# The first tap of each causal convolution goes from VectorE to ScalarE

## The chip, the cores and the metric

The kernel runs on the 8 cores of one Trainium2 chip, the same program on each, with other data. The cores do not exchange anything in the stretch that is changed. The metric is the device time of the slowest core in microseconds (us). The engines are named as in the profile: PE is TensorE (PEld its weight loads), DVE is VectorE, ACT is ScalarE, POOL is GpSimd, SP is SyncE. DMA transfers are issued from SP's queue and from ACT's; an issue takes its place in ACT's line like an instruction.

## The reference

One layer of a streaming encoder: an input projection, an SSD branch (Mamba-2) with a causal depthwise convolution ahead of it, a sparse attention branch whose keys an indexer picks, an output projection and a layer norm. The change touches only the convolution:

```python
def causal_dwconv(xbc, conv_prev, conv_w, conv_b):
    L = xbc.shape[1]
    xpad = jnp.concatenate([conv_prev.astype(xbc.dtype), xbc], axis=1)
    out = conv_b + xpad[:, 0:L] * conv_w[0]
    for j in range(1, CONV_W):
        out = out + xpad[:, j:j + L] * conv_w[j]
    return jax.nn.silu(out), xpad[:, -(CONV_W - 1):]
```

`CONV_W` is 4 and there are 1536 channels. The first tap with the bias is the line that begins with `out = conv_b`; three multiply-adds follow, then a SiLU. The kernel keeps channels on the 128 partitions, so weight and bias are one number per partition.

## The kernel before

Each core computes the projections of all 2048 prompt tokens that its scan needs and of its own 256 prompt tokens and 16 sample tokens. `plan_projections` lists the work as groups: one group is 128 output columns (a block) times a cut of tokens. The cuts of the part ahead of the own tokens are 512, 512, 512 and 256 columns wide, the own cut 272 (275 with the edges that the convolution wants). `ORDER` is the order of the groups, and `schedule` walks it once for every engine with that engine's functions, so that one walk fixes the order of the instructions on PE, ACT and DVE; semaphores do the rest.

The convolution is made for 52 groups, which `convs` lists and `conv_of` numbers (n). They come in two kinds. 32 are **made**: PE projects them (24 matmuls over 8 slices of the model dimension in three parts, L635), ACT copies the result out of PSUM into a slot of `raw` (L861 to L864, or L852 to L859 for the own cut). 20 are **reloaded**: they were projected earlier, stored to memory and come back by a DMA into a slot of `raw`; ACT issues that DMA two positions ahead (`reload`, L775 to L780), and before it waits until the convolution that used the slot is finished. In the changed stretch, from about 345 to 565 us, made and reloaded groups take turns until the reloaded ones are used up, with three slots of `raw` and three of `acc` (`NRAW`, `NACC`).

For group n the walk gives: PE the matmuls (if made), then the turn of n-2 (L688, transposes of the activated group for the scan's state) and the state product of n-4 (L703); ACT the copies or the reload of a later group with the small edge copies (L790 to L795), and then the SiLU of n-1 (L925); DVE the first tap (L1020) and the three multiply-adds (L1023) of n, and then the read of the turn of n-2 (L1228 for the B blocks, L1232 with a weight for the x blocks). So the turns of two groups stand behind the matmuls of each made group on PE: its own n-2, a made one, and at the next position that of a reloaded one. The semaphore `conv` counts the steps of the convolution, `silu` the SiLUs, `turned` the turns, `evac` the copies, `raw_in` the reloads. Each x block is one run over its five cuts; POOL makes low parts of weights beside it.

## Time and profile before

| what | before |
|---|---|
| median of 3 runs (lowest, highest) | 877.25 us (875.42, 908.03) |
| profiled execution, its own time | 879.68 us |
| its span, slowest core (2) | 877.8 us |
| spans of the 8 cores | 861.1 to 877.8 us |
| PE busy | 769.4 us (88%) |
| DVE busy | 622.4 us (71%), 1013 instructions |
| ACT busy | 359.4 us (41%), 638 instructions |
| POOL busy | 199.0 us (23%) |
| L1020, first tap, DVE | 27.4 us, 52 instructions |
| L1023, multiply-adds, DVE | 106.7 us, 156 instructions |

The span is the time from the first to the last instruction of the slowest core; the execution's own time has a little more around it. Busy times of engines overlap, so they do not add up to the span, and a share is a mean over stages with different limits. PE's busy time has the granted clock in it: the same matmul takes twice as long at the lower of the clock's two levels. In a row that lists instructions in order, the first number is the start in us from the beginning of the span, the second the time that it took; merged rows end with their count, and idle time ahead of a row stands in brackets with what ended it.

### The profile page before, as it was taken

The numbers are of one execution on the slowest core, as the hardware profiler recorded it, in microseconds if no ns is written. First come the engines' busy times: TensorE is split into PE (matmuls) and PEld (weight loads), VectorE is DVE, ScalarE is ACT, GpSimd is POOL, SyncE is SP. The second block draws the span as 40 slices with busy tenths as digits, with TensorE's granted clock in tenths as the row PEclk, the third lists the DMA queues.
The fourth block names the chain that finished last, engine by engine and source line by source line (L and its number), as shares of the span: only waits on it lengthen the run. The fifth ranks groups of instructions, "written<-read, shape, count | busy, mean of one in ns | idle before, by whom it ended". The sixth has DMA issues, their size and how long they took to land. (4 is left out here: it accounts for less than half of the span.)

```text
span 877.8 us, 12040 instructions; the slowest of 8 cores (861.1 to 877.8 us)
## 1 busy us (share of the span) xinstructions
PE 769.4 (88%) x4664; PEld 668.1 (76%) x4664; DVE 622.4 (71%) x1013; ACT 359.4 (41%) x638; POOL 199.0 (23%) x140
## 2 busy tenths in 40 slices
PE   4658998999997998788898999899995999999793
PEld 4436677999886897676777888798885778778793
DVE  2666767899999999968869745444556767675454
ACT  3223554256365622423323222454227555565322
POOL 5420004100353156201011000086642300004002
PEclk9787999999999999799999999999898999999997
DMA  8820011211232237101201000185244000022631
GB/s 234 263 69 14 13 35 53 105 47 59 94 113 91 91 101 207 43 19 55 67 14 61 14 25 25 33 281 192 74 164 171 24 1 13 13 96 60 214 115 52
DMA packets 38393, 74.86 MB, mean 85 GB/s; under 512 B 6080, under 2 KB 16992, under 8 KB 36544
## 3 DMA queue, kind: packets, MB, share of 16 engines
q1 hardware_dynamic: 22928, 51.20, 18.7%
q10 hardware_dynamic: 15408, 22.89, 7.9%
q8 instruction: 37, 0.61, 0.3%
q14 instruction: 20, 0.16, 0.1%
HBM read 59.54 MB, written 14.54 MB: 84 GB/s over the span
## 5 line engine op out<-in xcount | busy, mean ns | idle before, releaser
L635 PE MATMUL PS<-x_xh,w_wh 128*128 128x512 f32 (+3 forms) x416 | 160.3, 385 | 17.0 <-DVE index_qs L1002 8.5
L635 PE MATMUL PS<-x_xh,w_wl 128*128 128x512 f32 (+3 forms) x416 | 156.8, 377 | 0.0
L635 PE MATMUL PS<-x_xl,w_wh 128*128 128x512 f32 (+3 forms) x416 | 156.5, 376 | 0.0
L950 POOL TENSOR_TENSOR w_wl<-w_raw_w_raw,w_wh 128x512 fp32r<-128x512 f32 (+1 forms) x54 | 86.4, 1610 | 145.5 <-ACT w_wh L730 143.2
L1023 DVE SCALAR_TENSOR_TENSOR state_acc<-raw_raw,all_par,state_acc 128x512 f32<-128x512 f32 (+2 forms) x156 | 106.7, 684 | 5.5
L635 PEld LDWEIGHTS PS<-x_xh,w_wh 128*128 128x128 f32 (+1 forms) x416 | 81.3, 195 | 31.8 <-ACT index_qs L815 8.7
L1082 DVE TENSOR_SCALAR_CACHE_REDUCE spare_spare<-index_S,all_few 128x2048 bf16<-128x2048 f32 (+1 forms) x66 | 99.3, 1542 | 0.0
L635 PEld LDWEIGHTS PS<-x_xl,w_wh 128*128 128x128 f32 (+1 forms) x416 | 80.7, 194 | 15.0 <-issue 1.1
L635 PEld LDWEIGHTS PS<-x_xh,w_wl 128*128 128x128 f32 (+1 forms) x416 | 81.3, 195 | 13.9 <-issue 0.8
L883 ACT ACTIVATE PS<-index_S,all_few 128x1920 f32<-128x1920 f32 (+1 forms) x33 | 61.6, 1867 | 58.8 <-DVE all_few L1091 41.9
L948 POOL CAST w_wh<-w_raw_w_raw 128x512 fp32r<-128x512 f32 x28 | 21.6, 770 | 221.4 <-DMA w_raw_w_raw<-in_w_cols 221.4
L1757 POOL TENSOR_TENSOR w_wl<-w_raw_w_raw,w_wh 128x512 fp32r<-128x512 f32 x32 | 45.3, 1436 | 115.2 <-ACT w_wh L1644 115.1
L635 PE MATMUL PS<-own_xo_h,w_wh 128*128 128x272 f32 (+2 forms) x200 | 60.2, 301 | 11.1 <-POOL w_wl L950 11.1
L1068 DVE SCALAR_TENSOR_TENSOR index_S<-index_relu,all_wi,index_S 128x512 f32<-128x512 f32 (+2 forms) x70 | 46.8, 707 | 24.6 <-ACT index_relu L876 23.6
L2231 DVE TENSOR_TENSOR low_slots_ptl<-PS,top_slots_pth 128x512 fp32r<-128x512 f32 x62 | 41.7, 687 | 30.7 <-ACT top_slots_pth L2163 30.7
L1020 DVE TENSOR_SCALAR state_acc<-raw_raw,all_par 128x512 f32<-128x512 f32 (+2 forms) x52 | 27.4, 526 | 49.7 <-ACT raw_raw L864 42.0
L635 PE MATMUL PS<-own_xo_h,w_wl 128*128 128x272 f32 (+2 forms) x200 | 58.8, 294 | 0.0
L635 PE MATMUL PS<-own_xo_l,w_wh 128*128 128x272 f32 (+2 forms) x200 | 58.7, 293 | 0.0
L876 ACT ACTIVATE index_relu<-PS 128x512 f32<-128x512 f32 (+2 forms) x70 | 36.6, 543 | 54.0 <-PE PS L667 39.1
L2163 ACT CAST top_slots_pth<-PS 128x512 fp32r<-128x512 f32 x62 | 35.3, 585 | 39.0 <-PE PS L2121 37.0
L635 PEld LDWEIGHTS PS<-own_xo_h,w_wh 128*128 128x128 f32 (+1 forms) x200 | 38.4, 192 | 12.8 <-POOL w_wl L950 12.1
L1467 PE MATMUL PS<-own_xo_h,w_wh 128*128 128x272 f32 x128 | 40.1, 313 | 0.5 <-POOL w_wl L1757 0.5
(350 smaller groups left out, 1862.6 us busy)
## 6 DMA issues: line engine op xcount, KB each, us to landing
w_raw_w_raw<-in_w_cols SPq DMA_DIRECT2D x52, 256.0 KB, 3.9
w_raw_w_raw<-in_w_cols SPq DMA_DIRECT2D x16, 512.0 KB, 4.4
out_raw_raw<-in_w_out SPq DMA_DIRECT2D x8, 1024.0 KB, 6.8
x_raw_x_raw<-in_x_T ACTq DMA_DIRECT2D x2, 2048.0 KB, 14.8
raw_sp<-staged_st ACTq DMA_DIRECT2D x12, 256.0 KB, 2.2
raw_raw<-raw_sp ACTq DMA_DIRECT2D x8, 257.5 KB, 2.7
x_raw_x_raw<-in_x_T SPq DMA_DIRECT2D x1, 2048.0 KB, 18.7
v_sp<-staged_st ACTq DMA_DIRECT2D x8, 256.0 KB, 2.0
```

The costliest lines, as they stand in the source:

```text
L635: last = mm(PS[0:cols, i % 4, 0:w], weight(a, slot)[:, kt, 0:cols], x_of_tokens(x, kt, c0, w), start=(kt == 0 and n == 0), stop=(kt == KT ...
L876: ac(relu[0:SROWS[j], k % 2, 0:w], PS[0:SROWS[j], (4, 5, 7)[n % 3], 0:w], ACT.Relu).then_inc(relu_done, 1)
L883: ac(PS[:, 4:8, :].rearrange("p a c -> p (a c)")[:, 0:SEL[0][1]], codes, ACT.Sign, scale=-1.0, bias=cand[:, 0:1], accum_out=count[:, 0:1]) ...
L950: gp.tensor_tensor(weight(1, slot)[:, kk, 0:cols], raw_part, high_part, ALU.subtract).then_inc(w_lo, 1)
L1020: v.tensor_scalar(dst, src[:, 0:W], wgt[0], b.par[:, f, 7:8], ALU.mult, ALU.add).then_inc(conv, 1)
L1023: v.scalar_tensor_tensor(dst, src[:, j:j + W], wgt[j], dst, ALU.mult, ALU.add).then_inc(conv, 1)
L1068: ins_ = v.scalar_tensor_tensor(to, src, by, to, ALU.mult, ALU.add)
L1082: v.tensor_scalar(spare[0:SROWS[j], j - 1, 0:SEL[j][1]], code_view(j, n), cand[0:SROWS[j], j:j + 1], None, ALU.is_ge, ALU.add, accum_out=c ...
L1467: last = mm(to, (wh, wl)[a][:, k % NSW, kt, :], (xo_h, xo_l)[q][:, kt, PRE - XO:], start=(kt == 0 and n == 0), stop=(kt == KT - 1 and n == 2))
L1757: gp.tensor_tensor(wl[:, s, kk, :], w_raw[:, s, kk, :], wh[:, s, kk, :], ALU.subtract).then_inc(w_lo, 1)
L2163: nc.scalar.copy(pt[0][:, s].rearrange("p h c -> p (h c)"), PS[:, PT_BANK[c % 3], :]).then_inc(pt_hi, 1)
L2231: v.tensor_tensor(pt[1][:, s].rearrange("p h c -> p (h c)"), PS[:, PT_BANK[c % 3], :], pt[0][:, s].rearrange("p h c -> p (h c)"), ALU.subt ...
```

## The change

ACT makes the first tap with the bias, as an ACTIVATE with the function Identity whose scale and bias are the per-partition weight and bias, right behind its own copy of the group or, for a reloaded group, behind the reload that it issues and the edge copies. It writes `acc`. The first two groups (n = 0 and 1) keep the tap on DVE. The waits that the tap needs go with it to ACT: for the raw data, for the edges and for a free slot of `acc` (the turn or the SiLU of n-3). DVE waits for the tap instead. `conv` counts three steps a group in place of four.

```diff
--- before.py
+++ after.py
@@ -379,6 +379,7 @@
         padded, zeroed, coded, counted, chosen = sem("padded"), sem("zeroed"), sem("coded"), sem("counted"), sem("chosen")
         cand_ready, hit_ready, summed = sem("cand_ready"), sem("hit_ready"), sem("summed")
         pre_a, pre_v, suffix, weighed = sem("pre_a"), sem("pre_v"), sem("suffix"), sem("weighed")
+        tapped_early, tapped, FROM_TAP = sem("tapped_early"), sem("tapped"), 2
         conv, silu, tail_used = sem("conv"), sem("silu"), sem("tail_used")
         raw_in, ends_made = [sem(f"raw_in{i}") for i in range(NRAW)], sem("ends_made")
         turned, xw_ready, stated, s_out, last_st = (sem("turned"), sem("xw_ready"), sem("stated"), sem("s_out"),
@@ -761,6 +762,28 @@
                     act.wait_ge(chosen, CHOSEN - 5 * (NSEL - 1 - j))
                     act.dma_start(b.masks[0:SROWS[j], S_OFF[j]:S_OFF[j] + SEL[j][1]], mask_at(j)).then_inc(mask_st, 16)
 
+                def first_tap(i):
+
+                    n, W = conv_of[i], out_width(i)
+                    f = conv_row(GROUPS[i][1], GROUPS[i][2])
+                    if n < FROM_TAP:
+                        return
+                    if n == FROM_TAP:
+                        act.wait_ge(chosen, CHOSEN)
+                    if i < NMADE:
+                        act.wait_ge(evac, i + 1)
+                    else:
+                        act.wait_ge(raw_in[n % NRAW], 16 * n_back(i))
+                        act.wait_ge(ends_made, len([j for j in back[:back_of[i] + 1] if is_own(j) or GROUPS[j][3] == 0]))
+                    if n >= NACC:
+                        old = convs[n - NACC]
+                        if old in pre_of:
+                            act.wait_ge(turned, pre_of[old] + 1)
+                        else:
+                            act.wait_ge(silu, n - NACC + 1)
+                    ac(acc[:, n % NACC, 0:W], raw[:, n % NRAW, 0:W], ACT.Identity, scale=b.par[:, f, 3:4],
+                       bias=b.par[:, f, 7:8]).then_inc(tapped, 1)
+
                 def reload(m):
 
                     i = back[m]
@@ -769,7 +792,7 @@
                     if m == 0:
                         for s in range(NST):
                             act.wait_ge(st_out[s], 16 * b_out[s])
-                    wait(act, conv, 4 * (n - NRAW + 1))
+                    wait(act, conv, 3 * (n - NRAW + 1))
                     slot, arrived = raw[:, n % NRAW, :], raw_in[n % NRAW]
                     if is_own(i):
                         act.dma_start(slot[:, 0:OWN + 3], b.raw_sp[k, :, PRE - 3:SEQ]).then_inc(arrived, 16)
@@ -798,6 +821,7 @@
                     blk, kind, k, c0, w = GROUPS[i]
                     if blk is None:
                         ends_of(i)
+                        first_tap(i)
                         return
                     if i == last_raw + 2:
                         reload(0)
@@ -840,7 +864,7 @@
                         n = conv_of[i]
                         f = conv_row(kind, k)
                         slot = raw[:, n % NRAW, :]
-                        wait(act, conv, 4 * (n - NRAW + 1))
+                        wait(act, conv, 3 * (n - NRAW + 1))
                         if n == 0:
                             act.wait_ge(acc_done, NU)
                             act.wait_ge(par_in, 16)
@@ -862,6 +886,7 @@
                             act.wait_ge(tail_used, len([j for j in convs[:n + 1] if j < NMADE and not is_own(j)]))
                             cp(b.tail[:, k % 2, :], src[:, w - 3:w])
                             cp(slot[:, 3:3 + w], src).then_inc(evac, 1)
+                        first_tap(i)
 
                 def unit(n, j, c0, w, h):
                     if h == 0:
@@ -919,7 +944,7 @@
 
                 def silu_of(i):
                     n = conv_of[i]
-                    act.wait_ge(conv, 4 * (n + 1))
+                    act.wait_ge(conv, 3 * (n + 1))
                     if i == convs[0]:
                         act.wait_ge(mask_st, 16 * NSEL)
                     ac(silu_target(i), acc[:, n % NACC, 0:out_width(i)], ACT.Silu).then_inc(silu, 1)
@@ -1005,21 +1030,16 @@
                         n, W = conv_of[i], out_width(i)
                         f = conv_row(kind, k)
                         src, dst = raw[:, n % NRAW, :], acc[:, n % NACC, 0:W]
-                        if i < NMADE:
+                        wgt = [b.par[:, f, 3 + j:4 + j] for j in range(4)]
+                        if n < FROM_TAP:
                             dve.wait_ge(evac, i + 1)
+                            v.tensor_scalar(dst, src[:, 0:W], wgt[0], b.par[:, f, 7:8], ALU.mult, ALU.add
+                                            ).then_inc(tapped_early, 1)
+                            dve.wait_ge(tapped_early, n + 1)
                         else:
-                            dve.wait_ge(raw_in[n % NRAW], 16 * n_back(i))
-                            dve.wait_ge(ends_made, len([j for j in back[:back_of[i] + 1] if is_own(j) or GROUPS[j][3] == 0]))
-                        if n >= NACC:
-                            old = convs[n - NACC]
-                            if old in pre_of:
-                                dve.wait_ge(turned, pre_of[old] + 1)
-                            else:
-                                dve.wait_ge(silu, n - NACC + 1)
-                        wgt = [b.par[:, f, 3 + j:4 + j] for j in range(4)]
-                        v.tensor_scalar(dst, src[:, 0:W], wgt[0], b.par[:, f, 7:8], ALU.mult, ALU.add).then_inc(conv, 1)
+                            dve.wait_ge(tapped, n - FROM_TAP + 1)
                         for j in range(1, 4):
-                            dve.wait_ge(conv, 4 * n + j)
+                            wait(dve, conv, 3 * n + j - 1)
                             v.scalar_tensor_tensor(dst, src[:, j:j + W], wgt[j], dst, ALU.mult, ALU.add
                                                    ).then_inc(conv, 1)
 
```

The places at which the order of instructions changes are the same for all groups of a kind. The first is ACT, around a made group of 512 columns (n = 14), the reloaded one behind it (n = 15); `raw_raw` is a slot of `raw`, `state_acc` a slot of `acc`. Before:

```order
L861 COPY raw_raw<-all_few 128x3
L863 COPY all_few<-PS 128x3
L864 COPY raw_raw<-PS 128x512
L925 ACTIVATE state_acc<-state_acc 128x512
L780 DMA raw_raw<-raw_sp 128x259
L925 ACTIVATE state_acc<-state_acc 128x512
```

The copy out of PSUM is followed by the SiLU of the reloaded group before it, the issue of a later reload by the SiLU of the made group. The same place with the change:

```order
L885 COPY raw_raw<-all_few 128x3
L887 COPY all_few<-PS 128x3
L888 COPY raw_raw<-PS 128x512
L784 ACTIVATE state_acc<-raw_raw,all_par 128x512
L950 ACTIVATE state_acc<-state_acc 128x512
L803 DMA raw_raw<-raw_sp 128x259
L784 ACTIVATE state_acc<-raw_raw,all_par 128x512
L950 ACTIVATE state_acc<-state_acc 128x512
```

A tap (L784) stands between the copy and the SiLU, and another between the issue and the next SiLU. The second place is DVE over the groups n = 14 to 16; `state_b_tok` and `xw_xw` are the reads of turns. Before:

```order
L1020 TENSOR_SCALAR state_acc<-raw_raw,all_par 128x512
L1023 SCALAR_TENSOR_TENSOR state_acc<-raw_raw,all_par,state_acc 128x512 x3
L1020 TENSOR_SCALAR state_acc<-raw_raw,all_par 128x512
L1023 SCALAR_TENSOR_TENSOR state_acc<-raw_raw,all_par,state_acc 128x512 x3
L1228 COPY state_b_tok<-PS 128x4x128
L1020 TENSOR_SCALAR state_acc<-raw_raw,all_par 128x512
L1023 SCALAR_TENSOR_TENSOR state_acc<-raw_raw,all_par,state_acc 128x512 x3
L1232 TENSOR_TENSOR xw_xw<-PS,all_wgt 128x512
```

Each set of three multiply-adds has its tap ahead of it. With the change:

```order
L1043 SCALAR_TENSOR_TENSOR state_acc<-raw_raw,all_par,state_acc 128x512 x6
L1248 COPY state_b_tok<-PS 128x4x128
L1043 SCALAR_TENSOR_TENSOR state_acc<-raw_raw,all_par,state_acc 128x512 x3
L1252 TENSOR_TENSOR xw_xw<-PS,all_wgt 128x512
L1043 SCALAR_TENSOR_TENSOR state_acc<-raw_raw,all_par,state_acc 128x256 x3
```

The taps are gone from DVE's line; the six multiply-adds in one row are those of two groups, and the last row belongs to the group that follows (n = 17). PE's, POOL's and SP's lines are the same as before.

## Rows read from the trace of the kernel before

**Rows 1.** Waits, 345 to 565 us: who waited for whom, total us, times, longest.

```profile
DVE state_acc L1020 <- ACT raw_raw L864: 42.0, 16, 4.6
...
PE PS L688 <- ACT state_acc L925: 19.0, 15, 3.3
```

**Rows 2.** Groups by line and shape, 345 to 565 us: busy us, mean ns, idle ahead.

```profile
L925 ACT ACTIVATE state_acc<-state_acc 128x512 f32<-128x512 f32 x30 | 19.1, 636 | 36.8 <-DVE state_acc L1023 34.3 <-DVE state_acc L1020 2.5
...
L925 ACT ACTIVATE state_acc<-state_acc 128x256 f32<-128x256 f32 x10 | 4.3, 427 | 0.0
```

**Rows 3.** The same view, ACT, 850 to 878 us (L2359 scale, L2353 bias per partition).

```profile
L2359 ACT ACTIVATE out_hid<-out_hid,out_rstd 16x1024 f32<-16x1024 f32 x1 | 1.1, 1148 | 0.0
...
L2353 ACT ACTIVATE out_rstd<-out_mv,all_few 128x3 f32<-128x3 f32 x1 | 0.3, 296 | 1.1 <-DVE out_mv L2402 1.1
L2355 ACT ACTIVATE out_rstd<-out_rstd 128x3 f32<-128x3 f32 x1 | 0.2, 204 | 0.0
```

**Rows 4.** Instructions in order, ACT: start us, us, what, [idle before <-releaser].

```profile
488.62 0.59 ACT L864 COPY raw_raw<-PS 128x512 f32<-128x512 f32 x1
489.09 0.64 ACT L925 ACTIVATE state_acc<-state_acc 128x512 f32<-128x512 f32 x1
```

**Rows 5.** The same view, DVE, the tap behind that copy.

```profile
489.24 0.55 DVE L1020 TENSOR_SCALAR state_acc<-raw_raw,all_par 128x512 f32<-128x512 f32 x1 [2.19 <-ACT raw_raw L864]
```

**Rows 6.** The same view, PE, turns whose SiLU follows a copy.

```profile
378.36 0.99 PE L688 MATMUL PS<-all_ident,state_acc 128*128 128x128 f32 x4 [2.47 <-ACT state_acc L925]
...
408.47 0.66 PE L688 MATMUL PS<-all_ident,state_acc 128*128 128x128 f32 x4 [1.05 <-ACT state_acc L925]
...
423.51 0.44 PE L688 MATMUL PS<-all_ident,state_acc 128*128 128x128 f32 x2
...
489.79 0.66 PE L688 MATMUL PS<-all_ident,state_acc 128*128 128x128 f32 x4 [1.06 <-ACT state_acc L925]
```

**Rows 7.** The same view, DVE, multiply-adds of four groups, 421 to 436 us.

```profile
423.76 2.33 DVE L1023 SCALAR_TENSOR_TENSOR state_acc<-raw_raw,all_par,state_acc 128x512 f32<-128x512 f32 x3
...
427.42 1.59 DVE L1023 SCALAR_TENSOR_TENSOR state_acc<-raw_raw,all_par,state_acc 128x275 f32<-128x275 f32 x3
...
429.70 1.53 DVE L1023 SCALAR_TENSOR_TENSOR state_acc<-raw_raw,all_par,state_acc 128x256 f32<-128x256 f32 x3
...
432.50 2.32 DVE L1023 SCALAR_TENSOR_TENSOR state_acc<-raw_raw,all_par,state_acc 128x512 f32<-128x512 f32 x3
```

**Rows 8.** The same view, ACT, 421 to 436 us: reload issue, SiLUs, small copy.

```profile
426.12 0.33 ACTq L778 DMA_DIRECT2D raw_raw<-raw_sp  x1
...
426.77 0.63 ACT L925 ACTIVATE state_acc<-state_acc 128x512 f32<-128x512 f32 x1
...
431.63 0.19 ACT L790 COPY raw_raw<-all_few 128x3 f32<-128x3 f32 x1 [2.15 <-DVE state_acc L1023]
...
434.85 0.63 ACT L925 ACTIVATE state_acc<-state_acc 128x512 f32<-128x512 f32 x1 [2.10 <-DVE state_acc L1023]
```

**Rows 9.** The same view, PE, turns behind the short groups and the row after one.

```profile
399.44 1.12 PE L688 MATMUL PS<-all_ident,state_acc 128*128 128x128 f32 x4 [2.01 <-ACT state_acc L925]
...
435.54 0.66 PE L688 MATMUL PS<-all_ident,state_acc 128*128 128x128 f32 x4 [2.01 <-ACT state_acc L925]
443.11 0.61 PE L703 MATMUL PS<-xw_xw,state_b_tok 128*128 128x128 f32 x4
...
473.64 0.66 PE L688 MATMUL PS<-all_ident,state_acc 128*128 128x128 f32 x4 [1.33 <-ACT state_acc L925]
```

**Rows 10.** Stretches: length, busy us (count) of PE PEld DVE ACT POOL, PEclk, DMA.

```profile
437.00:440.00 3.00, 3.00 (x9) 2.32 (x8) 2.93 (x4) 1.48 (x3) 2.13 (x2) 0.50 0.30 88
476.00:479.00 3.00, 3.00 (x15) 2.50 (x14) 2.93 (x3) 0.76 (x2) 3.00 (x2) 1.00 0.25 80
```

**Rows 11.** Instructions in order, PE of core 5, the turn that answers 399.44.

```profile
395.28 0.66 PE L688 MATMUL PS<-all_ident,state_acc 128*128 128x128 f32 x4 [2.02 <-ACT state_acc L925]
401.26 0.61 PE L703 MATMUL PS<-xw_xw,state_b_tok 128*128 128x128 f32 x4
```

## The prediction

> **What bounds the kernel now.** The profiled execution took 879.68 us, 1.9 us more than its span of 877.8 us and 2.4 us above the median of the runs shown, 877.25 us. The change touches only the stretch from 345 to 565 us, so I began with the waits of that stretch [rows 1]. TensorE stands still for 19.0 us there, in 15 pieces, always before a turn (L688) and always for ScalarE's SiLU (L925). VectorE stands still for 42.0 us before its first taps, because ScalarE's copy out of PSUM has not come. A stretch in which VectorE waits 42 us for ScalarE is not held by VectorE alone. Next I looked at what stands on TensorE's path. It makes a group of projections, turns the group before the last, turns the reloaded group, and goes on. The second turn needs a SiLU, and that SiLU stands in ScalarE's queue behind the copy of the group that TensorE has just finished. So from the end of a made group to TensorE's restart the path runs through ScalarE: copy, SiLU, turn. At 488.62 the copy begins, at 489.09 the SiLU, 0.12 us before the copy ends [rows 4]; TensorE restarts at 489.79, after 1.06 us of idleness. There are six such waits of 1.05 to 1.06 us; the first and the last are in [rows 6].
>
> **The change, part by part.** It takes 50 first taps from VectorE and gives them to ScalarE (two of 52 stay). Nothing is moved past SP's or POOL's queue, and no DMA is added; the ACT queue's reloads keep their places.
>
> *The price of a tap on ScalarE.* The trace has no ACTIVATE with both a scale and a bias per partition. Without either, 512 columns take 0.636 us and 256 take 0.427 us [rows 2], so 0.418 us for 512 more and 1.054 us for 1024. With a scale per partition, 1024 columns take 1.148 us, 0.094 more; with a bias per partition, three columns take 0.296 us where a bare one takes 0.204 us, 0.092 more [rows 3]. Both together: 0.636 + 0.186 = 0.82 us for 512 columns, and 0.62 us for 256 and 275. The ends are 0.64 us (operands free) and 0.83 us. I take 0.82, since each operand has its own row and nothing in the rows lets one hide the other.
>
> *Where TensorE waits for the SiLU behind a copy.* The tap needs the whole copy, so it begins 0.03 us behind the copy's end, as VectorE's does (489.24, the copy ending at 489.21 [rows 4, 5]), and the SiLU begins 0.12 us ahead of the tap's end: 489.21 + 0.03 + 0.82 - 0.12 = 489.94 in place of 489.09, **0.85 us later**, and so does the turn. With a tap of 0.64 us it is 0.67. This holds at the six waits of 1.05 us, at 378.36 (2.47 us), where a table load and a SiLU follow a copy in the same way, and where a SiLU of 256 columns releases a turn with no idle time to see, the row at 423.51 being one of four of that kind, each behind a group's matmuls, a turn and a state product [rows 6]. The made groups of the last two blocks have no reloaded group between them; there the SiLU is a whole group ahead of its turn, and that group's matmuls hide the tap.
>
> *Where VectorE sets the end.* Behind three of those four, at the short groups, TensorE waits for a SiLU that waits for VectorE: 2.01 us at 399.44 and 435.54, 1.33 us at 473.64 [rows 9]. I followed one of these stretches from 423 us. The multiply-adds (STT) of the first group begin 0.03 + 0.82 + 0.03 = 0.88 us after its copy, now 0.03 + 0.55 + 0.03 = 0.61, so +0.27 on the row of 423.76 [rows 5, 7]. The reload's issue at 426.12 waits for them, and behind it come three small copies and a tap of 0.62 us, which begins 0.13 us behind the old place of the SiLU: 426.77 + 0.27 + 0.13 + 0.62 = 427.79. The next multiply-adds stand at 427.82, now 427.42, +0.40. That SiLU, the copy behind it and the copy's own tap come 0.27 + 0.63 = 0.90 us later, but VectorE has one tap less to do, and for the multiply-adds of 429.70 the two about cancel: +0.0. They end 1.53 us on, at 431.23; behind them stand the reload's issue (0.33 and the step to the next, 0.40 with its start), a small copy (0.19) and a tap (0.88 with its start and the step to VectorE), so 432.70 in place of 432.50, +0.20 [rows 7, 8]. So the SiLU of 434.85 and the turn of 435.54 come 0.2 us later than now, although the turns before them came 0.85 later: 0.65 of the 0.85 is given back, and the 2.01 us wait shrinks to about 1.3.
>
> Path without the clock: 6 + 1 waits of 0.85 us, one of the four short ones that nothing follows (0.85), three at 0.2: 5.95 + 0.85 + 0.6 = **+7.4 us**.
>
> *The clock.* From a 2.01 us wait at 435.54 to the next row at 443.11 are 7.57 us, and the granted clock in 437 to 440 is 0.50, the lower level of 1.2 GHz. Behind 473.64, with 1.33 us, it is 1.00 in 476 to 479 [rows 9, 10]. The same work on core 5, where the clock stayed up behind a wait of 2.02 us, took 5.98 us [rows 11]. So a spell at the lower level costs 1.6 us. The two waits of 2.01 us shrink to 1.3, beside the 1.33 us that left the clock up: -3.2 us. The six of 1.05 grow to 1.90 us, nearer to 2.01 than to 1.33. Not all of them will fall, as core 5 shows; I take four and a half of six, +7.2 us, with none and six as ends. Clock together: +4.0 us.
>
> Sum: 7.4 + 4.0 = +11.4 us, 877.25 + 11.4 = **889 us**.
>
> A rule speaks against the change outright. The Trainium skill, "ScalarE: Activation LUTs", Rules for kernel authors, puts adds and multiplies on VectorE and not on ScalarE. The trace agrees: 0.55 us on VectorE at 489.24, 0.82 by my price on ScalarE. Charged to each of 50 taps as a pure difference, the rule would give about 50 x 0.27 = 13.5 us, an estimate near my sum by another road, which the places above do not support: most taps are hidden.
>
> **The rivals.**
>
> *Tap on the path, clock stays up (25%).* The new waits of 1.9 us leave TensorE at the upper level, as the 1.33 us one did and as core 5 did once at 2.02. 7.4 - 3.2 = +4.2: 881 us.
>
> *VectorE's relief decides (10%), the other side.* Four taps go from VectorE between 423 and 436 us, some 1.9 us (0.55 for 512 columns, a little less for the others). If VectorE holds the end there, the waits of 2.01, 2.01 and 1.33 us shrink by 1.9, 1.9 and 1.33, with the two spells of 1.6: -8.3 us. With a tap of 0.64 us, eight places cost 8 x 0.67 = 5.4: -2.9, 874 us. It decides if ScalarE has each tap ready before VectorE ends the group before. For it: VectorE's taps do follow each other without idleness there. Against it: the order puts the tap of a reloaded group behind a reload that itself waits for VectorE's last multiply-add, so VectorE pays issue and tap again. The Trainium skill, "Perfetto Trace Analysis", Optimizing Scalar/DVE Operations, is on this rival's side: it sees sense in moving work to Scalar when VectorE is saturated. By that rule this rival would be the result; the 42.0 us in [rows 1] say that VectorE is not saturated where TensorE waits.
>
> *All of it goes wrong together through one mechanism (15%).* The ACT queue becomes the stretch's bound: reloads, taps and copies in one line keep the 2.01 us waits as they are. Nothing is given back (3 x 0.65 = 2.0), the two old spells remain, and all six new ones come: 7.4 + 2.0 + 9.6 = +19.0, 896 us. The point is a tap that costs clearly more than 0.83 us, or reloads that arrive after their tap is due.
>
> *As forecast (50%)*: 884 us (tap 0.64, three spells: 8 x 0.67 + 0.3 - 3.2 + 4.8) to 891 (six spells).
>
> **How the numbers follow.** The likeliest case gives 889. For 8 in 10 I leave out the gain (10%) and the upper part of the queue-bound case: 879 to 896, which also holds the ends of the tap's price. Against 877.25 us, 2%, about what a measurement of this kernel can tell from no change, is 17.5 us: below 859.7 or above 894.8. No case reaches the lower bound, 0.02 for what I do not see. Above it lies most of the queue-bound case: 0.12. The rest, 0.86, stays within.
>
> **What would show it.** Right: the new ACTIVATE on state_acc with 512 columns at about 0.82 us, 30 of them; TensorE's waits before L688's counterpart 1.9 us where they are 1.05, at six places, and four near 0.85 that are hardly visible now; those of 2.01 us down to 1.3; the granted clock at 0.50 behind most of the 1.9 us waits; VectorE busy some 26 us less with no gain in the span. Wrong: a tap near 0.64 us, or one that begins before the copy ends; waits of 1.05 us unchanged; short-group waits that vanish, which would make VectorE the bound there and the third case right; a clock at 1.00 throughout, which takes 7 us off the sum; or waits outside 345 to 565 us that differ at all.

## The result, and the profile after

The changed kernel takes **890.59 us** in the median of 4 runs (886.54 to 906.55). Against the kernel before, run beside it, the ratio is **1.0145, 95% interval [1.01, 1.0191]**: 8.8 to 16.8 us slower on 877 us. A second measurement of the same kernel gave 888.83 us and 1.0126 [1.0093, 1.0159]. The medians of before beside them, 891.46 and 878.34 us, hold runs in which one half of the chip ran at a lower clock; the ratios leave such runs out. The profiled execution took 889.6 us, its span on the slowest core (0) 887.8.

Waits of the changed kernel, 345 to 565 us (who waited for whom, total us, times, longest):

```profile
DVE state_acc L1043 <- ACT state_acc L784: 81.4, 39, 6.1
...
PEld PS L689 <- ACT state_acc L950: 31.6, 19, 4.2
PE PS L689 <- ACT state_acc L950: 27.3, 17, 3.8
ACT state_acc L784 <- DVE state_acc L1043: 23.0, 11, 2.8
```

The third row answers to the lower one of [rows 1]: TensorE stood still for 19.0 us before turns (core 2), now for 27.3 (core 0). VectorE's waits have changed their name, from the copy to the tap, and grew from 42.0 to 81.4 us. Over the whole span VectorE is 594.8 us busy (622.4 before) and ScalarE 394.9 (359.4): the work moved, and the end came later.

The price of the tap, ScalarE by line and shape in the same stretch (busy us, mean ns, idle ahead):

```profile
L784 ACT ACTIVATE state_acc<-raw_raw,all_par 128x512 f32<-128x512 f32 x30 | 24.4, 815 | 15.5 <-DVE state_acc L1043 14.5
...
L784 ACT ACTIVATE state_acc<-raw_raw,all_par 128x256 f32<-128x256 f32 x10 | 6.0, 601 | 10.1 <-DVE state_acc L1043 8.4 <-PE PS L689 1.4
L784 ACT ACTIVATE state_acc<-raw_raw,all_par 128x275 f32<-128x275 f32 x9 | 5.6, 617 | 0.5
```

One of the six places, ScalarE of core 0 in order (start us, us): copy, tap, SiLU, where [rows 4] had copy and SiLU alone.

```profile
413.10 0.59 ACT L888 COPY raw_raw<-PS 128x512 f32<-128x512 f32 x1
413.73 0.82 ACT L784 ACTIVATE state_acc<-raw_raw,all_par 128x512 f32<-128x512 f32 x1
414.45 0.61 ACT L950 ACTIVATE state_acc<-state_acc 128x512 f32<-128x512 f32 x1
```

The tap begins 0.04 us behind the copy's end (413.69), the SiLU 0.10 us ahead of the tap's end. TensorE of the same core (idle time ahead in brackets); the rows answer to [rows 6] and [rows 9]:

```profile
376.88 0.66 PE L689 MATMUL PS<-all_ident,state_acc 128*128 128x128 f32 x4 [3.31 <-ACT state_acc L950]
...
385.14 0.44 PE L689 MATMUL PS<-all_ident,state_acc 128*128 128x128 f32 x2 [0.79 <-ACT state_acc L950]
...
405.05 0.66 PE L689 MATMUL PS<-all_ident,state_acc 128*128 128x128 f32 x4 [1.89 <-ACT state_acc L950]
...
412.62 0.60 PE L689 MATMUL PS<-all_ident,state_acc 128*128 128x128 f32 x4
415.11 0.66 PE L689 MATMUL PS<-all_ident,state_acc 128*128 128x128 f32 x4 [1.90 <-ACT state_acc L950]
...
436.40 0.66 PE L689 MATMUL PS<-all_ident,state_acc 128*128 128x128 f32 x4 [1.39 <-ACT state_acc L950]
```

2.47 us became 3.31, 1.05 became 1.89 and 1.90, the turn that waited for nothing visible waits 0.79, and 2.01 became 1.39. Behind the wait at 405.05 the next turn comes 7.57 us later; where the clock stays up (core 1) that step takes 5.98. Granted clock (PEclk, the third number from the end) behind three of the 1.9 us waits:

```profile
407.00:410.00 3.00, 3.00 (x10) 2.35 (x10) 1.76 (x3) 1.34 (x2) 0.00 (x0) 0.65 0.15 44
417.00:420.00 3.00, 3.00 (x10) 2.34 (x9) 1.93 (x5) 1.12 (x2) 0.00 (x0) 0.61 0.19 47
447.00:450.00 3.00, 3.00 (x15) 2.47 (x14) 1.94 (x3) 1.34 (x2) 0.00 (x0) 1.00 0.17 44
```

**A yardstick for the rest.** Every core runs 40 turns in this stretch (transposes with more than 0.3 us between them count as two), in the same order in both kernels. From the start of the third turn to that of the last I call the stretch. Its median over the 8 cores was 188.1 us before and is 197.3 (197.2 in the second profile): **+9.2 us**; the means are 187.5 and 197.4. What lies ahead (mean 372.1 and 370.7 us) and behind (312.2 and 313.1) did not grow with it, but differs from core to core by 6 to 11 us, which is why the slowest core's time tells less than the stretch. From the slowest core of the profile before (core 2) to that of the profile after (core 0) the span grows by 10.0 us: 8.1 of them lie in the stretch, 1.9 outside it and within that spread.

A *spell* is a time behind a wait in which the granted clock is at the lower of its two levels, 1.2 GHz. Each step between two turns takes the same time on all cores to within 0.05 us, or a whole spell more, some 1.6 us (behind the 4th turn also 1.3 or 2.6 to 2.8). So the stretch splits into two parts. The *path* is what the steps take with the clock up: the sum of the least times of each step, less 1.6 us for each of the two steps in which all cores had a spell (behind the 12th and the 26th turn). It is 183.2 before and 191.1 after, **+7.9 us of path**. The *clock* is the mean of the spells over the cores: 4.1 us before (behind the 4th, 9th and 17th turn) and 6.0 in both profiles after, **+1.9 us of clock**. Together they give the 9.9 us between the means, to 0.1 us.

### The profile page after: what moved, and what is told of

Its sections match the earlier page's. It is cut to its first block and busy times, and to the rows that moved or that the text cites. A ratio compares the mean times of both kernels' runs of the same rounds, so it can differ in the third digit from the quotient of the medians.

```text
span 887.8 us, 12091 instructions; the slowest of 8 cores (874.2 to 887.8 us)
## 1 busy us (share of the span) xinstructions
PE 771.5 (87%) x4664; PEld 670.1 (75%) x4664; DVE 594.8 (67%) x963; ACT 394.9 (44%) x688; POOL 202.6 (23%) x140
## 5 line engine op out<-in xcount | busy, mean ns | idle before, releaser
L1043 DVE SCALAR_TENSOR_TENSOR state_acc<-raw_raw,all_par,state_acc 128x512 f32<-128x512 f32 (+2 forms) x156 | 109.5, 702 | 89.1 <-ACT state_acc L784 82.8
L975 POOL TENSOR_TENSOR w_wl<-w_raw_w_raw,w_wh 128x512 fp32r<-128x512 f32 (+1 forms) x54 | 83.2, 1551 | 149.6 <-ACT w_wh L731 147.4
L636 PEld LDWEIGHTS PS<-x_xh,w_wh 128*128 128x128 f32 (+1 forms) x416 | 81.7, 196 | 28.1 <-issue 11.4
L636 PEld LDWEIGHTS PS<-x_xh,w_wl 128*128 128x128 f32 (+1 forms) x416 | 81.4, 196 | 14.1 <-issue 0.8
L973 POOL CAST w_wh<-w_raw_w_raw 128x512 fp32r<-128x512 f32 x28 | 28.2, 1009 | 215.3 <-DMA w_raw_w_raw<-in_w_cols 215.3
L784 ACT ACTIVATE state_acc<-raw_raw,all_par 128x512 f32<-128x512 f32 (+2 forms) x50 | 36.6, 732 | 26.1 <-DVE state_acc L1043 23.0
L689 PE MATMUL PS<-all_ident,state_acc 128*128 128x128 f32 x140 | 23.1, 282 | 27.5 <-ACT state_acc L950 27.3
```

What stands on the lines that cost most here:

```text
L636: last = mm(PS[0:cols, i % 4, 0:w], weight(a, slot)[:, kt, 0:cols], x_of_tokens(x, kt, c0, w), start=(kt == 0 and n == 0), stop=(kt == KT ...
L784: ac(acc[:, n % NACC, 0:W], raw[:, n % NRAW, 0:W], ACT.Identity, scale=b.par[:, f, 3:4], bias=b.par[:, f, 7:8]).then_inc(tapped, 1)
L975: gp.tensor_tensor(weight(1, slot)[:, kk, 0:cols], raw_part, high_part, ALU.subtract).then_inc(w_lo, 1)
L1043: v.scalar_tensor_tensor(dst, src[:, j:j + W], wgt[j], dst, ALU.mult, ALU.add).then_inc(conv, 1)
```

## The experiments

Spells are counted by core: six turns on 8 cores make 48 (the changed kernel: 96, two profiles). The six are the turns that waited 1.05 us before, the 10th, 12th, 18th, 20th, 26th and 28th; the 9th, 17th and 25th stand behind the short groups.

| kernel | stretch, median us | ratio to before | spells behind the six turns |
|---|---|---|---|
| before | 188.1 | 1 | 0 of 48 |
| the change | 197.3, 197.2 | 1.0145, 1.0126 | 48 of 96 |
| tap behind the SiLU | 194.4 | 1.0156 [1.0091, 1.0221] | 3 of 48 |
| tap without operands | 188.0 | 1.0021 [1.0005, 1.0037] | 0 of 48 |
| waits filled | 191.6 | 1.0031 [1.0011, 1.0052] | 0 of 48 |
| earlier wait filled | 197.3 | none | 21 of 48 |
| made groups only | 202.6 | none | 39 of 48 |
| reloaded groups only | 186.2 | 0.9994 [0.9971, 1.0017] | 0 of 48 |
| before, waits filled | 183.9 | 0.9977 [0.9961, 0.9992] | 0 of 48 |
| before, SiLU first | 177.2 | 0.99 [0.9872, 0.9928] | 0 of 48 |
| reloaded tap early | 180.2 | none | 0 of 48 |
| SiLU first, reloaded tap early | 168.7 | 0.9824 [0.9797, 0.9851] | 0 of 48 |
| SiLU first, all taps | 170.5 | none | 0 of 48 |

"None" stands where no ratio was formed. The three kernels with the SiLU first run some turns without idleness between them; there the turns are told apart by counting their transposes. The last column leaves out spells behind other turns, the 4th, 9th and 17th above all; the text names them where they count.

### Where the loss sits: the change again, and its clock taken out

> The changed kernel once more, beside the kernel before on the same chip, as the mark for the others of this group. Path theory (the SiLU that TensorE waits for now stands behind the tap, 0.85 us later at each place): 888 to 892 us, 12 to 13 us above before, with six waits of 1.90 us between 400 and 500 us. The two rivals, that the clock's spells are most of the loss and that VectorE's waits for taps are, expect the same time here.

Measured: 888.83 us, 1.0126 [1.0093, 1.0159]; the waits of 1.90 us are there. It serves as the mark.

```diff
                 def turn(i):
                     n, w = conv_of[i], GROUPS[i][4]
-                    pe.wait_ge(silu, n + 1)
                     wait(pe, xw_ready, pre_of[i] - 1)
+                    if n in (5, 13, 15, 23, 25, 33, 35):
+                        for _ in range(6):
+                            mm(PS[:, 4 + pre_of[i] % 2, :], xo_h[:, 0, 0:P], xh[:, 0, 0:512], start=True, stop=True)
+                    pe.wait_ge(silu, n + 1)
```

> The changed kernel with six more matmuls of 512 columns (some 1.3 us together) on TensorE ahead of the wait for the SiLU, at the first turn and at the six places of 1.90 us; they write the PSUM bank that the turn then overwrites. The order on ScalarE and VectorE is untouched, and the matmuls end before the SiLU does. Path theory: the turns start when they did, the idle time in front of them is 0.6 us in place of 1.9, no spell at the lower clock follows, and what comes back is the spells alone, 3 to 4 us: 886 to 888. Clock theory, spells as most of the 12 us: 879 to 882. VectorE theory: no difference, 890.

TensorE of core 0, the two places of 405.05 and 415.11 above (L691 the fill, L694 the turns), and the granted clock behind the first:

```profile
403.34 1.64 PE L691 MATMUL PS<-x_xh,own_xo_h 128*128 128x512 f32 x6
405.48 0.66 PE L694 MATMUL PS<-all_ident,state_acc 128*128 128x128 f32 x4 [0.50 <-ACT state_acc L955]
...
411.48 0.60 PE L694 MATMUL PS<-all_ident,state_acc 128*128 128x128 f32 x4
411.83 1.63 PE L691 MATMUL PS<-x_xh,own_xo_h 128*128 128x512 f32 x6
413.98 0.66 PE L694 MATMUL PS<-all_ident,state_acc 128*128 128x128 f32 x4 [0.51 <-ACT state_acc L955]
```

```profile
407.00:410.00 3.00, 3.00 (x15) 2.47 (x14) 1.63 (x3) 1.34 (x2) 0.00 (x0) 1.00 0.15 44
```

The step from turn to turn is 6.00 us, not 7.57, and the clock 1.00. The stretch falls by 5.6 us to 191.6, all of it spells (one core keeps one, behind the 4th turn). The path stays to 0.3 us (191.4 by the least times): with this order of the two waits a turn that waits for its SiLU starts 0.09 us later, filled or not. The time, 881.08 us, lies in the span that I had given to the clock theory, which says that spells are most of the loss, and 5 us below that of the path theory. But the spells are not most of the loss, because the kernel before has spells too, and the next run takes those away.

### The same fill in the kernel before

```diff
+                    if n in (5, 11, 21):
+                        for _ in range(6):
+                            mm(PS[:, 4 + pre_of[i] % 2, :], xo_h[:, 0, 0:P], xh[:, 0, 0:512], start=True, stop=True)
```

> The kernel before, with six more matmuls of 512 columns on TensorE ahead of the three turns that now wait 2.47, 2.01 and 2.01 us, into the PSUM bank that the turn overwrites. Clock as a cost of its own (1.6 us behind nearly each of these waits): the stretch from the third turn to the last falls from 188.1 to 183.2 us, the kernel to about 873. Rival, that VectorE is behind in these places and would take the time back: the next waits grow, and the stretch stays at 187 to 188, the kernel at 877.

TensorE of core 0, the place of the 2.01 us wait:

```profile
392.93 1.64 PE L691 MATMUL PS<-x_xh,own_xo_h 128*128 128x512 f32 x6
395.13 0.66 PE L694 MATMUL PS<-all_ident,state_acc 128*128 128x128 f32 x4 [0.56 <-ACT state_acc L955]
```

The stretch takes 183.9 us on every core (183.9 to 184.0): the spells are gone, and only the 0.09 us at each wait, some 0.6 us together, come on top. The kernel gains less, 0.9977 [0.9961, 0.9992], some 2 us where I had expected 4; why the slowest core passes on only half is open. With both kernels filled the change costs 191.6 - 183.9 = **7.7 us, the path alone**; with the spells of both it costs 9.2. By these medians the clock's part of the loss is 1.5 us.

### The tap's operands

```diff
-                    ac(acc[:, n % NACC, 0:W], raw[:, n % NRAW, 0:W], ACT.Identity, scale=b.par[:, f, 3:4],
-                       bias=b.par[:, f, 7:8]).then_inc(tapped, 1)
+                    ac(acc[:, n % NACC, 0:W], raw[:, n % NRAW, 0:W], ACT.Identity).then_inc(tapped, 1)
```

> The changed kernel with the tap's ACTIVATE as a bare Identity: the weight and the bias of the first tap are left out of the computation, nothing else. Path theory: the tap takes 0.63 to 0.65 us for 512 columns in place of 0.815, the six waits come to 1.72 to 1.73 us, and with eight places of 0.17 us the time falls by about 1.4 us, to 889. Clock theory: what decides is whether a wait of 1.72 us still leads to a spell; if it does not, 3.7 us more come back, 885. VectorE theory: its own waits for the tap get 0.17 us shorter at each of 50 groups, at most 8 us, 882 to 886.

The kernel leaves out the weight and the bias of the first tap. By line and shape (core 3), and TensorE of core 0 at the same two places:

```profile
L786 ACT ACTIVATE state_acc<-raw_raw 128x512 f32<-128x512 f32 x30 | 18.9, 631 | 15.4 <-DVE state_acc L1054 14.5
```

```profile
401.75 0.66 PE L691 MATMUL PS<-all_ident,state_acc 128*128 128x128 f32 x4 [1.71 <-ACT state_acc L951]
...
407.73 0.60 PE L691 MATMUL PS<-all_ident,state_acc 128*128 128x128 f32 x4
410.04 0.66 PE L691 MATMUL PS<-all_ident,state_acc 128*128 128x128 f32 x4 [1.71 <-ACT state_acc L951]
```

815 - 631 = 184 ns for two operands. The Trainium skill, "ScalarE: Activation LUTs", What ACT_TABLE_LOAD costs, gives some 93 ns for each pointer operand, and the run agrees. The waits are 1.70 to 1.71 us, as expected, and no core has a spell behind any of them: 0.19 us less, here and at most of the neighbouring waits, is the difference between none of 48 and half. The time fell by 9.6 us (888.83 to 879.27), more than any of the theories had: the path by 3.3 us (191.15 to 187.86), since the shorter tap counts not at eight places but at most steps of the short groups as well, and the spells from 6.0 us to 0.7.

### The tap on the other side of the SiLU

```diff
-                        first_tap(i)
+                        late.append(i)
...
                     ac(silu_target(i), acc[:, n % NACC, 0:out_width(i)], ACT.Silu).then_inc(silu, 1)
+                    while late and conv_of[late[0]] <= n + 1:
+                        first_tap(late.pop(0))
```

> The changed kernel, but on ScalarE the tap of group n stands behind the SiLU of group n-1, not ahead of it. Path theory: the six waits of 1.90 us go back to 1.05 to 1.2, and the wait at the first turn from 3.31 to about 2.5, about 5.9 us back; the multiply-adds begin about 0.6 us later, so the waits behind the short groups grow from 1.3 to 2 or 3 us and take 2 to 4 us of it again: 885 to 888. Clock theory (spells at the lower clock behind waits near 1.9 us are most of the loss): with 1.1 us waits no spells there, so 880 to 882. VectorE theory (what costs is that the multiply-adds wait for the tap): they wait longer than in the changed kernel, so 891 or more.

TensorE of core 0 behind the short groups:

```profile
401.63 0.66 PE L691 MATMUL PS<-all_ident,state_acc 128*128 128x128 f32 x4 [2.40 <-ACT state_acc L954]
...
410.19 0.66 PE L691 MATMUL PS<-all_ident,state_acc 128*128 128x128 f32 x4 [1.98 <-ACT state_acc L954]
```

The first wait is back at 2.47 us. Of the 48 waits at the six turns 30 are back at 1.05 and seven, all at the 12th turn, at 1.29, so it is the tap's place ahead of the SiLU that had made them longer. The other eleven, at the 10th, 18th and 26th turn as in the second row above, are 1.98 us: there the SiLU now waits for VectorE, which gets its taps later. The short groups take back all of the gain and not 2 to 4 us: TensorE waits 2.40 us behind them (1.39 in the change), and the path is 191.3 us, as in the change. The stretch gains 2.8 us, by fewer spells; the time, 892.99 us, does not tell it from the change. So the path theory had the waits, and its time, 885 to 888, was missed.

### Made and reloaded groups apart

```diff
+        ON_ACT = [n for n, i in enumerate(convs) if i >= NMADE]
...
-                    if n < FROM_TAP:
+                    if n not in ON_ACT:
                         return
```

> Half the change: only the 20 reloaded groups have their tap on ScalarE, the made groups keep theirs on VectorE, so no tap stands between a copy out of PSUM and the SiLU behind it. Stretch from the third turn to the last, which took 188.1 us before and 197.2 with the change. Path theory: all of the loss sits at the made groups' copies; the waits of 1.05 us and of 2.47 us stay as before, the four places with a wait near 0.79 us show none, and the stretch takes 187 to 189 us, the kernel 876 to 879. Rival, a ScalarE queue that is too long as a whole: 20 of 50 taps cost two fifths, about 3.7 us more than before in the stretch, some 881.

> The other half of the change: only made groups have their tap on ScalarE, behind their copy; the reloaded ones keep theirs on VectorE. Path theory: the whole loss is here. The waits of 1.90 us at six places, 3.31 at the first turn and some 0.8 us at four short places are all there, the path is 7 to 9 us longer than before, and with spells at the lower clock behind the waits of 1.90 us the stretch from the third turn to the last takes 194 to 198 us (before 188.1, whole change 197.2), the kernel 884 to 889. Rival, that the loss is spread over all taps: 30 of 50, about 193.6, kernel 883 or less.

The second has `n >= FROM_TAP and i < NMADE` in the first line. Reloaded groups alone, TensorE of core 0, the 7th and the 9th turn:

```profile
383.76 0.66 PE L691 MATMUL PS<-all_ident,state_acc 128*128 128x128 f32 x4 [1.32 <-ACT state_acc L952]
...
391.60 0.66 PE L691 MATMUL PS<-all_ident,state_acc 128*128 128x128 f32 x4 [1.39 <-ACT state_acc L952]
```

The stretch takes 186.2 us, with the waits at 1.05, 2.47 and, behind the short groups, 1.39, no place of 0.79, and a time equal to before: the path theory, 0.8 us under its range. But its gain of 1.9 us on the kernel before is not path. The path is 184.5 us, 1.3 more than before, because the waits ahead of the one that shrank grew by more (0.64 to 1.3 us in the row of 383.76); what fell is the spells, from 4.1 to 0.9 us, since none follows the wait that went from 2.01 to 1.39. Made groups alone: 202.6 us, 5 more than the whole change and above the 194 to 198 expected. TensorE of core 0 there:

```profile
394.17 0.66 PE L691 MATMUL PS<-all_ident,state_acc 128*128 128x128 f32 x4 [1.95 <-ACT state_acc L952]
...
401.75 0.61 PE L706 MATMUL PS<-xw_xw,state_b_tok 128*128 128x128 f32 x4
404.25 0.66 PE L691 MATMUL PS<-all_ident,state_acc 128*128 128x128 f32 x4 [1.89 <-ACT state_acc L952]
...
411.81 0.60 PE L691 MATMUL PS<-all_ident,state_acc 128*128 128x128 f32 x4
414.31 0.66 PE L691 MATMUL PS<-all_ident,state_acc 128*128 128x128 f32 x4 [1.90 <-ACT state_acc L952]
```

Its path is 190.0 us, 1.1 below the change's; so by themselves the made groups' taps cost 6.8 us of path and the reloaded ones' 1.3, together about the 7.9 of the change. What it has more of is spells: 39 of 48 behind waits of 1.89 and 1.90 us that are no longer than those of the change, where 48 of 96 have one. The difference sits at the 10th, 18th and 20th turn (24 of 24 and 12 of 48). What differs ahead of them is the wait of the 9th turn and the 17th: 1.95 us here, with a spell behind it in 11 of 16 cases, and 1.39 there, with none of 32. The time is 891.65 us. So the reloaded groups' taps shortened that wait and saved the spells behind it; that they also saved those behind the next turns is a guess, which the next run puts to the test.

### Does the earlier wait decide?

The fill of above, at n = 13 and 31 alone.

> The changed kernel with six more matmuls of 512 columns ahead of only two turns: the one that waits 1.90 us first after the short groups (tenth turn) and the one that waits 1.31 us (twenty-fifth). The turns right behind those two in the line of waits, the twelfth and the twenty-sixth, keep their waits of 1.90 us unfilled; in the changed kernel each of these two was followed by a spell of 1.6 us on 8 of 8 cores, in both profiles. Theory of the wait alone (its length decides whether a spell follows): both places keep their spells on nearly all cores, at the tenth turn they go from some 4 of 8 to none, and the stretch from the third turn to the last falls by 0.8 us from 197.2. Theory of the line of waits (idleness of TensorE shortly before counts too, so that the same 1.90 us does no harm behind a busy stretch): at the twelfth and the twenty-sixth turn the spells go on most cores although their waits are as long as ever, and the stretch falls by 2.5 to 4 us to 193.5 to 194.7.

TensorE of core 4, the 10th turn filled and the 12th behind it; then the 25th filled and the 26th; and the granted clock behind the 12th and the 26th:

```profile
394.93 0.66 PE L694 MATMUL PS<-all_ident,state_acc 128*128 128x128 f32 x4 [0.50 <-ACT state_acc L955]
...
400.92 0.60 PE L694 MATMUL PS<-all_ident,state_acc 128*128 128x128 f32 x4
403.50 0.63 PE L694 MATMUL PS<-all_ident,state_acc 128*128 128x128 f32 x4 [1.99 <-ACT state_acc L955]
...
470.62 0.76 PE L694 MATMUL PS<-all_ident,state_acc 128*128 128x128 f32 x4 [1.98 <-ACT state_acc L955]
471.16 1.91 PE L709 MATMUL PS<-xw_xw,state_b_tok 128*128 128x128 f32 x8
```

```profile
405.00:408.00 3.00, 3.00 (x15) 2.48 (x14) 1.93 (x5) 1.12 (x2) 0.00 (x0) 1.00 0.18 47
473.00:476.00 3.00, 3.00 (x12) 2.43 (x11) 2.29 (x4) 1.13 (x2) 0.00 (x0) 0.77 0.15 44
```

Half and half. Behind the 12th turn 3 of 8 cores have a spell, where it was 16 of 16, with a wait that is even 0.09 us longer; that speaks against the wait alone. Behind the 26th all 8 have one still, although the wait ahead is gone; that speaks against the line of waits. And behind the 18th and the 20th, which nothing touched but the waits' 0.09 us, 5 of 8 have one where 2 of 16 had. The stretch stays at 197.3 us; the profiled execution took 884.2 us. So neither the length of the wait nor the wait just ahead says which 1.9 us wait is followed by a spell; that stays open.

### Versions that beat both kernels

If the SiLU behind a copy is what TensorE waits for, it can go ahead of the copy, with no tap moved at all:

```diff
+        SILU_FIRST = [n for n, i in enumerate(convs) if i < NMADE and n > 3 and convs[n - 1] >= NMADE and GROUPS[i][4] == 512]
...
+                    if conv_of.get(i) in SILU_FIRST:
+                        silu_of(convs[conv_of[i] - 1], True)
                     act.wait_ge(proj, i + 1)
```

> The kernel before with one other order on ScalarE: at made groups of 512 columns the SiLU of the reloaded group ahead stands before the copy out of PSUM, not behind it; all taps stay on VectorE. Path theory (the place of that SiLU behind the copy makes the six waits of 1.05 us): they vanish or fall under 0.3 us, at least 5 us back, the stretch from the third turn to the last takes 180 to 184 us in place of 188.1, the kernel 869 to 873. Rival, that VectorE's five and a half us of tap and multiply-adds a pair of groups, with its reads, set the pace as soon as that SiLU is out of the way: new waits for VectorE of 0.5 to 1 us, the stretch at 185 to 188, the kernel 874 to 877.

ScalarE of core 0, and the turn that waits for it on TensorE:

```profile
403.72 0.63 ACT L957 ACTIVATE state_acc<-state_acc 128x512 f32<-128x512 f32 x1 [1.82 <-DVE state_acc L1060]
404.25 0.18 ACT L890 COPY raw_raw<-all_few 128x3 f32<-128x3 f32 x1
```

```profile
404.43 0.63 PE L692 MATMUL PS<-all_ident,state_acc 128*128 128x128 f32 x4 [0.62 <-ACT state_acc L957]
```

The path theory holds, with more than its 180 to 184 us: 177.2 us, 870.82 us, ratio 0.99. Of the 10.0 us between the means some 6.7 are path and 3.3 are spells: behind the waits of 2.01 us, which stay, 6 of 16 cores have one, where it was 14 of 16. The SiLU now waits for VectorE's multiply-adds, and the wait here is 0.62 us, where VectorE is the next limit. So taking work off VectorE should pay now. The reloaded groups' tap can go to ScalarE ahead of the reload's issue, which waits for VectorE:

```diff
                         ends_of(i)
                         first_tap(i)
+                        if back_of[i] + 1 < len(back):
+                            reload(back_of[i] + 1)
```

The two lines are taken out further up; `ON_ACT` is the reloaded groups' list of above.

> The same order of that SiLU, and in addition the 20 reloaded groups have their tap on ScalarE, ahead of the issue of the next reload and not behind it; the made groups keep theirs on VectorE. Path theory: no tap stands between a copy and a SiLU that TensorE waits for, VectorE has one tap in two less, so the waits of 1.05 us go and no VectorE wait takes their place: the stretch from the third turn to the last takes 178 to 182 us, the kernel 866 to 871. Rival, that a tap on ScalarE costs time wherever it stands: 187 us or more, 877 or more.

```profile
397.09 0.59 ACT L893 COPY raw_raw<-PS 128x512 f32<-128x512 f32 x1
397.57 0.83 ACT L787 ACTIVATE state_acc<-raw_raw,all_par 128x512 f32<-128x512 f32 x1
...
403.09 0.63 ACT L957 ACTIVATE state_acc<-state_acc 128x512 f32<-128x512 f32 x1 [1.43 <-DVE state_acc L1060]
```

```profile
403.81 0.63 PE L692 MATMUL PS<-all_ident,state_acc 128*128 128x128 f32 x4 [0.23 <-ACT state_acc L957]
```

The tap runs in the time in which ScalarE waited for VectorE, the SiLU comes earlier, and the wait is 0.23 us. **864.59 us, ratio 0.9824 [0.9797, 0.9851]**, the best version of the study; the stretch is 168.7 us, 9 below what I had expected at the lowest. No wait of the stretch has a spell behind it any more, so 4.1 of the 19.4 us are clock. To split its gain:

> Only the 20 reloaded groups have their tap on ScalarE, ahead of the issue of the next reload; the SiLU stays behind the copy, as before. It splits the gain of the version with both (stretch 168.7 us against 188.1 before; 177.2 with the new place of the SiLU alone). Path theory: the six waits of 1.05 us and the one of 2.47 stay, so most of the gain is not to be had without the SiLU's new place; the 2.01 us waits shrink, their spells go, and the stretch takes 182 to 185 us, the kernel 873 to 876. Rival, two gains that simply add: 188.1 - (177.2 - 168.7) = 179.6 us, the kernel 869 or less.

TensorE of core 0 behind a short group:

```profile
427.66 0.66 PE L691 MATMUL PS<-all_ident,state_acc 128*128 128x128 f32 x4 [1.09 <-ACT state_acc L952]
```

The stretch takes 180.2 us, next to the rival's 179.6 and below the path theory's 182 to 185; the time, 871.81 us in the median, lies between the two. 7.9 us for the early taps and 10.9 for the SiLU's place make 18.8 of the 19.4 that both give together: the gains add. The early taps take 4.7 us off the path although the 1.05 us waits stay, because the short groups are VectorE's: the wait behind them falls from 2.01 to 1.09 us, and the spells behind it go. One rival is untested: with the tap the edge copies, too, come ahead of the reload's issue, and no run moves these alone. The kernel before (core 2) leaves little for them on VectorE, which waited 0.8 us in the whole stretch for an edge copy (L790):

```profile
L1020 DVE TENSOR_SCALAR state_acc<-raw_raw,all_par 128x512 f32<-128x512 f32 x30 | 17.2, 573 | 45.6 <-ACT raw_raw L864 42.0 <-issue 2.5 <-ACT raw_raw L790 0.8
```

And the change in full, in the better order:

> The change as it is (50 taps on ScalarE) in the better order: the SiLU of the reloaded group ahead of the copy at made groups of 512 columns, the taps of reloaded groups ahead of the issue of the next reload. Path theory: the taps as such cost nothing once no SiLU that TensorE waits for stands behind one; the waits of 1.90 us are gone, and the stretch takes 168 to 174 us (168.7 with the reloaded taps alone), the kernel 864 to 870. Rival, that a tap of 0.82 us behind each copy delays VectorE and with it the turns wherever it stands: 0.27 us at VectorE or 0.85 at the turns for each of some twenty made groups, 174 to 186 us, the kernel 871 or more.

170.5 us (869.98), as the path theory had it: 17.6 us below before, with the 50 taps that cost 9.2 in the order of the change. The taps of the made groups bring nothing there (1.8 us more than without them); the reloaded groups' part is the gain.

## Why the prediction was right and where it was not

**What held.** The time, 890.59 against 889 forecast, in the range. The price of the tap: 0.815 us for 0.82 with 512 columns, 0.617 and 0.601 for 0.62. The SiLU's delay: 2.47 to 3.31, 1.05 to 1.89, nothing to 0.79, at the places named. What the short groups give back: 2.01 to 1.39, forecast 1.3. Path together +7.9 us, or +7.7 between the two filled kernels, for +7.4 forecast. Inside this sum two errors of size: I had 0.65 us given back at three places, 1.95, and the steps between the turns there show 0.58, 0.58 and, where the wait of 1.33 us did not shrink at all, 0.36, so 1.5; and the last turn of the stretch comes 0.19 us later, where I had put nothing.

**The step that failed: the clock.** Forecast +4.0 us, measured +1.5 (filled kernels) to +1.9 (spells counted). The price of a spell was right, 1.6 us each time, and so was the end of those behind the 2.01 us waits (-2.7 us in the mean over the cores, -3.2 forecast). The number of new ones was not: I took four and a half of six, 7.2 us, and there are three of six, 4.8 us. I judged each wait by its own length. The run with made groups alone has waits of the same 1.9 us and 4.9 of six. Length matters (none at 1.71 us), but it does not settle the count, and the run with two earlier waits filled shows that the wait just before does not settle it either; what does stays open. With the measured clock my sum would have been 886 to 887; that the forecast came nearer to the median was luck, one term too large beside a loss of the slowest core that the stretch does not hold.

**The chances.** I gave 0.86 to a time within 2% and called 2% about what a measurement can tell from no change. The runs tell more: the intervals here are 0.2 to 0.7% wide on each side, and the loss of 1.45% stands clear of zero, [1.01, 1.0191]. The step from the sum to the chances failed here: a forecast of +11.4 us was a forecast of a measurably slower kernel, and should have been read so.

**The rivals.** "Clock stays up" was right at half of the new waits, and its time, 881, was not. "The queue as the bound" did not come: the tap cost what was forecast, and the 2.01 us waits shrank. "VectorE's relief decides" was wrong for the change and right for another order: with the reloaded groups' taps ahead of the issue the path falls by 4.7 us, and behind it, as in the change, it grows by 1.3, as the case against it said. The rule against adds and multiplies on ScalarE (the Trainium skill, "ScalarE: Activation LUTs", Rules for kernel authors) would, by my estimate, have charged all 50 taps; with the SiLU first the same 50 taps make the stretch 6.7 us shorter (177.2 to 170.5), so here the place decides and not the engine's price. The other rule, to move work off a saturated VectorE ("Perfetto Trace Analysis", Optimizing Scalar/DVE Operations, in the Trainium skill), holds where VectorE releases the SiLU, and not where a copy does.

## What to carry to other kernels

Before moving an operation to an engine that has time, look at what stands in that engine's queue behind the new place and who waits for it: the same 20 taps cost 1.3 us of path behind a reload's issue and gave 4.7 us ahead of it, and the others cost 0.84 us wherever a SiLU that TensorE needs stands behind them. Try the order first: the SiLU ahead of the copy gave 10.9 us, some 7 of them path, with no work moved to another engine. And in a sum of path and clock keep the two apart by filling the bound engine's waits in both kernels; the difference of the filled ones is the path.

## What the runs showed of the hardware

Spells at the lower clock come mostly in one size: a step between two turns takes its least time or some 1.6 us more. The exceptions are 2.6 to 2.8 us behind the 4th turn, and some 0.7 with the tap behind the SiLU, where the next wait shrank from 1.98 to 1.05 us and so hid the rest. In the change they came behind 48 of 96 waits of 1.9 us, without the operands behind none of 48 at 1.71, and behind the waits of 2.01 us on 14 of 16 cores in the kernel before and on 6 of 16 with the SiLU first. Six matmuls of 512 columns in such a wait kept the clock at 1.00 while the turn started as before, to 0.1 us. That is a cheap test, and in the kernel before it was a small gain. Spells do not all begin alike: behind the 26th turn the turn itself and the state product are already slow (0.76 and 1.91 us in the rows of core 4, for 0.63 and 1.06 elsewhere), behind the 12th the turn of 415.11 still runs at its usual 0.66. What picks the place, beyond the wait's length, stays open.
